# Loading three units of the output weights into the low-part slots of the gate weights

**Profile.** The page is one execution under the profiler, slowest core; times in us unless marked ns, Lnnn a source line. Parts: engine busy times, 40 slices in busy tenths (PEclk is TensorE's granted clock), DMA queues, the critical chain, the costliest instruction groups (busy, mean ns, idle before and its releaser), DMA issues.

```text
span 1177.5 us, 22875 instructions
## 1 busy us (share of the span) xinstructions
PE 1147.6 (97%) x8645; PEld 1127.8 (96%) x8645; DVE 802.6 (68%) x1242; ACT 444.1 (38%) x797; POOL 610.4 (52%) x457
## 2 busy tenths in 40 slices
PE   8999999999998999699999999999999999999997
PEld 7999999999998987699999999999999999999997
DVE  6458999854555237988585858584849585867646
ACT  6444444332343335542423333333333333333313
POOL 2066788304122347566565647474747373737316
PEclk9999999999999999899999999999999999999999
DMA  8411111112154223212121111212121212121134
GB/s 281 128 36 55 36 55 54 37 42 60 38 151 110 97 90 127 72 37 73 37 70 37 48 59 36 71 36 71 36 71 36 71 36 71 36 71 36 55 143 164
DMA packets 102360, 84.53 MB, mean 72 GB/s; under 512 B 2722, under 2 KB 89378, under 8 KB 102298
## 3 DMA queue, kind: packets, MB, share of 16 engines
q1 hardware_dynamic: 102258, 83.68, 22.9%
q10 hardware_dynamic: 48, 0.10, 0.0%
HBM read 72.86 MB, written 11.38 MB: 72 GB/s over the span
## 4 chain that ended last, share of the span: by engine, by line
PE 86%; DVE 5%; POOL 4%; issue 3%; DMA 1%; ACT 1%; DVEq 0%; SPq 0%; POOLq 0%; ACTq 0%
PE ps L410 27%; PE ps L412 27%; PE ps L411 27%; DVE w_ring L1611 1%; POOL o_last L837 1%; POOL h_ring L795 1%; DMA f_raw<-in_w_ffn_in 1%; PE ps L1801 1%; PE ps L1905 1%; POOL st L617 1%; PE ps L1924 1%; DMA gain_pre<-in_norm_mix_pre 1%; PE ps L2031 1%; PE ps L2030 1%; DVE x_lo L1605 0%
## 5 line engine op out<-in xcount | busy, mean ns | idle before, releaser
L1747 DVE TENSOR_TENSOR ffn_acc<-ps,ffn_acc 128x516 f32<-128x516 f32 x264 | 183.7, 696 | 7.9 <-PE ps L412 2.6
L410 PE MATMUL ps<-xn_hi,w_hi 128*128 128x350 f32 (+2 forms) x576 | 187.2, 325 | 1.1 <-DVE xn_lo L1306 1.1
L412 PE MATMUL ps<-xn_lo,w_hi 128*128 128x350 f32 (+2 forms) x576 | 185.2, 322 | 0.0
L411 PE MATMUL ps<-xn_hi,w_lo 128*128 128x350 f32 (+2 forms) x576 | 185.0, 321 | 0.0
L410 PE MATMUL ps<-x_hi,w_ring 128*128 128x256 f32 x616 | 175.2, 284 | 5.9 <-DVE e_s L1625 3.8
L410 PE MATMUL ps<-x,w_ring 128*128 128x260 f32 x616 | 175.4, 285 | 1.6 <-issue 1.2
L411 PE MATMUL ps<-x,w_ring 128*128 128x260 f32 x616 | 175.3, 285 | 0.0
L412 PE MATMUL ps<-x,w_ring 128*128 128x260 f32 x616 | 174.9, 284 | 0.0
L411 PE MATMUL ps<-x_hi,w_ring 128*128 128x256 f32 x616 | 173.9, 282 | 0.0
L412 PE MATMUL ps<-x_lo,w_ring 128*128 128x256 f32 x616 | 173.9, 282 | 0.0
L410 PE MATMUL ps<-act_hi,w_ring 128*128 128x258 f32 x560 | 158.2, 283 | 0.1
(11 more groups left out here) (256 smaller groups left out, 2670.6 us busy)
## 6 DMA issues: line engine op xcount, KB each, us to landing
f_raw<-in_w_ffn_in SPq DMA_DIRECT2D x42, 512.0 KB, 3.9
raw<-in_w_in SPq DMA_DIRECT2D x24, 512.0 KB, 3.8
f_raw<-in_w_ffn_out SPq DMA_DIRECT2D x22, 512.0 KB, 4.1
x_st<-in_x_prompt SPq DMA_DIRECT2D x8, 512.0 KB, 8.2
raw<-in_w_out SPq DMA_DIRECT2D x8, 512.0 KB, 6.4
h_ring<-in_x_prompt SPq DMA_DIRECT2D x8, 512.0 KB, 4.1
h_scratch<-h_ring SPq DMA_DIRECT2D x8, 512.0 KB, 3.1
h_fin<-h_scratch SPq DMA_DIRECT2D x8, 512.0 KB
```

The source lines that it names most:

```text
L410: nc.tensor.matmul(out, hi, mhi, start=first, stop=False, skip_group_check=resumes)
L411: nc.tensor.matmul(out, lo, mhi, start=False, stop=False, skip_group_check=resumes)
L412: return nc.tensor.matmul(out, hi, mlo, start=False, stop=last, skip_group_check=resumes)
L1747: v.tensor_tensor(a, tile_banks(i), a, ALU.add).then_inc(s_acc, 1)
```

**Old kernel.**

- time, median of 3 runs: 1179.01 us (1177.52 to 1179.39)
- span of the profiled execution: 1177.5 us (it has no separate time)
- TensorE busy: 1147.6 us, 97%
- VectorE busy: 802.6 us, 68%
- ScalarE busy: 444.1 us, 38%
- GpSimd busy: 610.4 us, 52%
- TensorE's mean granted clock, as a share of full: 0.993
- chain that ended last: TensorE 86%, VectorE 5%, GpSimd 4%, issue 3%, DMA 1%, ScalarE 1%

**Computes.**

```python
# one layer; prompt (1024 + 16 meta tokens) and 8 samples of one token each
xn = rms_norm(h, n_mix_pre)
q, k, v, g, a, b = split(xn @ w_in)          # w_in: 1024 x 3072
o = retention(rotary(q), rotary(k), v)       # chunks of 128 tokens; samples: S = gamma S + k^T v, o = q S
ret_out = (o * rsqrt(mean(o * o) + EPS)) * silu(g)
conv_out = silu(layer_norm(causal_conv31(a * sigmoid(b))))
mix = concatenate([ret_out, conv_out]) @ w_out      # w_out: 1024 x 1024
h = h + rms_norm(mix, n_mix_post)
gate, up = split(rms_norm(h, n_ffn_pre) @ w_ffn_in)
h = h + rms_norm((silu(gate) * up) @ w_ffn_out, n_ffn_post)
# returned: h of prompt and samples, retention states, last rows of the convolution's input
```

**Modification.** Units 0 to 2 of the output weights are loaded into slots 0 to 2 of `w_lo` (under the name `wo_raw`), each as soon as the gate job that last reads the slot is done, with the issue standing behind the four stores of the states. ScalarE writes their high parts from there in chunk 5, unit 0 ahead of the conversions `conv_hi(0)` and `ret_hi(0)`, units 1 and 2 behind them, and VectorE subtracts in place. Unit 3 is still loaded into `raw`, since `q_spread` lies in slot 3. Units 4 to 6 are loaded into `raw` as soon as the state stores have landed and the earlier unit's high part is written. VectorE's and TensorE's order of work is the same as before.

```diff
+        wo_raw = at("wo_raw", [P, 3, D], C + SLOTS * 4096 + SLOTS * 4096)
...
-            for r in range(SLOTS):
+            for r in range(3):
+                sp.wait_ge(s_job, 3 * N_IN - SLOTS + r + 1)
+                sp.dma_start(wo_raw[:, r, :].rearrange("p (k n) -> p k n", k=KT),
+                             w_out_v[:, :, r * P:(r + 1) * P]).then_inc(raw_in[r], 16)
+            sp.wait_ge(s_state[3], 32)
+            sp.wait_ge(s_os, SLOTS)
+            load_unit(3, w_out_v[:, :, 3 * P:4 * P], N_IN + SLOTS)
+            for r in range(3):
                 sp.wait_ge(s_state[r], 32)
-                sp.wait_ge(s_os, r + 1)
-                load_unit(r, w_out_v[:, :, r * P:(r + 1) * P], N_IN + r + 1)
+                sp.wait_ge(s_whi, N_IN + r + 1)
+                load_unit(r, w_out_v[:, :, (SLOTS + r) * P:(SLOTS + r + 1) * P], N_IN)
             sp.wait_ge(s_R, TILES + 1)
             sp.dma_start(ret_prompt[0, 0].rearrange("h d e -> d h e"), R[:, TILES % 2]).then_inc(s_rp, 16)
-            for r in range(SLOTS):
-                load_unit(r, w_out_v[:, :, (SLOTS + r) * P:(SLOTS + r + 1) * P], N_IN + SLOTS + r + 1)
+            load_unit(3, w_out_v[:, :, 7 * P:8 * P], N_IN + 2 * SLOTS)
...
             def w_split_hi(n):
 
+                src = wo_raw if N_IN <= n < N_IN + 3 else raw
...
-                s.copy(w_hi[:, n % SLOTS, :], raw[:, n % SLOTS, :]).then_inc(s_whi, 1)
+                s.copy(w_hi[:, n % SLOTS, :], src[:, n % SLOTS, :]).then_inc(s_whi, 1)
...
             for n in range(TILES):
                 if n + 1 < TILES:
                     v_tok(n + 1)
-                if n == 6:
-                    w_split_hi(N_IN)
                 if n == 7:
                     w_split_hi(N_IN + 3)
                 if n >= 1:
                     y_silu(n - 1)
-                if n == 6:
-                    w_split_hi(N_IN + 1)
...
                 if n == 6:
                     wo_evac(0)
-                    w_split_hi(N_IN + 2)
...
                 if n == 5:
+                    w_split_hi(N_IN)
                     conv_hi(0)
                     ret_hi(0)
+                    w_split_hi(N_IN + 1)
+                    w_split_hi(N_IN + 2)
...
             def w_split_lo(n):
+                src = wo_raw if N_IN <= n < N_IN + 3 else raw
                 dve.wait_ge(s_whi, n + 1)
-                v.tensor_tensor(w_lo[:, n % SLOTS, :], raw[:, n % SLOTS, :],
+                v.tensor_tensor(w_lo[:, n % SLOTS, :], src[:, n % SLOTS, :],
                                 w_hi[:, n % SLOTS, :].bitcast(F32), ALU.subtract).then_inc(s_wlo, 1)
```

**After the run.** Run time stayed within half a per cent, up by 0.34%.

| | before | after |
|---|---|---|
| time, median of 6 runs each | 1178.38 us (1177.0 to 1179.39) | 1182.51 us (1181.53 to 1184.08) |
| span of the profiled execution | 1177.5 us | 1182.2 us (its own time 1184.08 us) |
| TensorE busy | 1147.6 us | 1147.9 us |
| idle before the first output product | 2.39 us | 5.17 us |

The ratio is 1.0034, with a 95% interval of 1.0025 to 1.0044: slower by about 4.0 us (2.9 to 5.2). TensorE does the same work in the same busy time; what grew is a wait.

The account below looks back on a forecast made before the run. The prediction took TensorE to bound the kernel and added 1.05 us for the split, 0.3 us of waiting and 0.5 us of low clock: 1179.0 + 1.9 = 1180.9 us, 8 times in 10 between 1178.4 and 1183.6.

Parts of the forecast that it names:

- The path: Before the first output product: 2.39 us idle, ended by VectorE's low-part split, traced back to ScalarE's conversions, not the loads.
- The split's own price: ScalarE's split of unit 0, between normalisation and conversions in chunk 5, adds 1.05 us on the path.
- The wait for unit 0: At ScalarE's split: unit 0, issued at 340 us, lands at 346.4, ScalarE free at 346.1; 0.3 us more.
- The low clock: Around the first output product: more time at the lower granted clock, an estimated 0.5 us.
- the bound of 0.2%: Whole kernel: slower by over 0.2% given chance 0.30, within 0.2% 0.62, faster by over 0.2% 0.08.
- The rival that it named: Unit 0, queued behind state stores, lands two microseconds later, shifting the path, longer low clock: 1183 us; no separate chance.

Follow-up runs that it names:

- the place alone: The kernel before, with only ScalarE's split of unit 0 moved ahead of the conversions in chunk 5 and the loads unchanged: 1181.31 us, ratio 1.0042.

**Why the prediction was right in direction and short in size.**

**Main cause.** ScalarE's 1.04 us split of unit 0 was put between the normalisation of chunk 5 and the two conversions of the mix (ScalarE's high parts of the convolution's and the retention's output, of which GpSimd and VectorE then make the low parts), and it waited 1.72 us there for its data. All that follows in order (GpSimd's low part of the convolution, VectorE's low part of the retention output, mask, k scaling, low-part split, first output product) came 2.77 us later, and TensorE's wait grew from 2.39 to 5.17 us. With the split put back behind the conversions and everything else left as changed, the ratio to before was 0.9995 (0.9986 to 1.0005); with that split alone moved ahead in the kernel before, 1.0042 (1.0027 to 1.0058), against 1.0034 (1.0025 to 1.0044) for the whole change.

**The path was right.** The prediction followed it from the row that ended TensorE's wait (VectorE's low-part split) back to ScalarE's conversions, and said that the loads had never been what ended the wait. With loads and both splits of unit 0 moved into idle time, VectorE's included, the wait vanished and the kernel took 0.9975 (0.9965 to 0.9985) of the time before. The early loads under the old order of ScalarE and VectorE (the ratio of 0.9995) gained nothing that can be told from zero.

**The split's own price was right**: 1.05 us foretold, 1.04 measured. With the loads issued ahead of the state stores, so that no wait for data was left, the wait of TensorE was 3.33 us, 0.94 more than before, and the ratio 1.0019 (1.0010 to 1.0028).

**The wait for unit 0 was mis-sized**, and this is the step that failed: 0.3 us foretold, 1.72 measured. The prediction let the data land 6.4 us after the issue, the median of eight loads before, and so took a load that is issued a microsecond earlier for one that lands earlier. Unit 0 was now issued the moment the last of the four state stores (512 KB each) had been issued, and took 7.81 us (339.60 to 347.41 us); the kernel before issues it a microsecond later behind the same stores, at 341.00 us, and there it took 6.7:

```profile
341.00 6.72 SPq L449 DMA_DIRECT2D raw<-in_w_out  x4
```

Counted from the issue of the first store, the data landed after 11.8 us in the kernel after (335.62 to 347.41), and after 11.7 us in the kernel before (335.99 to 347.7) and in the kernel before with the split alone moved ahead (334.86 to 346.6). The earlier issue bought nothing. The median itself was not too low for loads behind the stores: the four loads there took 6.0 to 6.7 us before, the four later ones 4.6 to 7.6, with a median of 6.4 each. Issued some thirteen microseconds ahead of the stores, the three loads took 5.5 to 7.5 us and ScalarE waited for none. The Trainium skill's page "DMA: Bandwidth & Descriptors", section "Queues, rings and completion order", says that each of the transfer engines takes the descriptors of one issuing queue in ring order. The trace agrees in so far as an earlier issue behind the same stores did not land earlier; how the time divides between the queue and the shared bandwidth (263 to 304 GB/s between 342 and 350 us) no run here separates.

**The low clock was a small part of the difference.** The prediction added 0.5 us; in the two profiled executions the first output product took 6.12 us before and 6.44 after, 0.32 more. At full clock it takes 4.5 us (4.50 and 4.52 in two of the runs), so the kernel before already paid most of that price.

**What is left.** Idle time and clock make 3.1 us in the pair of profiles; the measured ratio says 4.0 (2.9 to 5.2). The other kernels are off by as much and to the same side, each set against the one profiled execution of the kernel before (2.39 us of idle time, 6.12 us for the product): with the split behind the conversions the sum is -1.6 us and the ratio -0.6, with the loads ahead of the stores 0.9 and 2.2, with the place alone 3.1 and 4.9, with both splits in idle time -4.0 and -2.9. It would be so if the kernel before were usually about a microsecond faster than the execution of it that was profiled, and an estimate says that it is: in every run that lists both, the time is 1.7 to 1.9 us above the span, which makes 1179.2 to 1179.4 us of that execution's span of 1177.5, the upper end of the six times before (1177.0 to 1179.39, median 1178.38). Two of the others were profiled in executions faster than their own median (1174.92 against 1176.19 us with the split behind the conversions, 1177.62 against 1179.12 with the loads ahead of the stores), which adds to the gap there. The clock of the kernel before may fall behind the wait in only a part of its executions. That a wait of the same length can leave the clock at full was seen with the split behind the conversions (below); that the kernel before does so was not seen, and stays open. In 26 further runs of the kernel before, ten with a mean granted clock of 0.994 took 1177.96 us on average and ten with 0.996 took 1176.38, so its executions do differ by that much with the clock; but the clock of the first 40 us differs between executions too (0.96 and 1.00), and these figures do not say which stretch it was.

As for the whole, 1.9 us was foretold and about 4.0 came: within the range, but over the bound of 0.2% where the prediction gave three chances in ten. The rival that it named, unit 0 landing late behind the stores with the whole path behind it, is what happened: ScalarE's wait was 1.4 us longer than foretold, of the two that the rival allowed. The longer stretch at the low clock that it added was 0.32 us.

**What to carry to other kernels.**

An operation that is moved earlier on an engine's in-order program is paid for by everything behind it there: before moving it, look which of the following operations others wait for, and put it behind those, or into idle time that ends later than its data comes. A load that is issued earlier behind the same stores need not land earlier: here two megabytes of stores stood ahead of it, and the data came 11.7 to 11.8 us after the first of them was issued, whether the load followed 4.0 or 5.0 us behind it. So its landing is better counted from the start of that backlog than from its own issue, and to have it sooner it must be issued ahead of the backlog. And when a late buffer looks like the limit, read what ended the wait: here that was VectorE's order, and only moving VectorE's split as well turned the early loads into a gain.

**What the runs showed of the hardware that was not expected.**

The clock does not always fall after the same wait. With 2.38 us of idle time before the first output product (the split behind the conversions) the granted clock stayed at full, and the product took 4.52 us to its copy; with 2.39 us in the kernel before it fell to the lower level behind the product's start and the product took 6.12 us. The stages of that run, where the kernel before shows 0.81 and 0.50 in the two behind the product's start:

```profile
352.00:354.00 2.00, 1.16 (x7) 1.16 (x8) 2.00 (x3) 0.85 (x3) 0.00 (x0) 1.00 1.21 293
354.00:356.00 2.00, 2.00 (x13) 2.00 (x13) 1.48 (x6) 0.00 (x0) 1.01 (x1) 1.00 0.87 217
```

So a wait of this length costs itself, and in one of these two executions it cost another 1.6 us.

VectorE's low part of the retention output (128x1536) took 3.49 us where GpSimd's operation of the same shape was under way when it began, and ended 1.6 us after GpSimd's end in the kernel after (353.14 and 354.75 us). In chunk 7 of the kernel before, with a shorter overlap (GpSimd from 375.35 us for 3.23 us, until 378.58), the same operation took 2.34 us:

```profile
375.35 3.23 POOL L663 TENSOR_TENSOR mix<-u,mix 128x1536 fp32r<-128x1536 f32 x1
...
377.84 2.34 DVE L1463 TENSOR_TENSOR mix<-gT,mix 128x1536 fp32r<-128x1536 f32 x1 [1.62 <-ACT mix L991]
```

The Trainium skill's page "SBUF — State Buffer" (section "SBUF: two separate sides") says that a VectorE instruction with two SBUF inputs and a GpSimd instruction that reads SBUF share a pair of ports, that whichever starts first holds it for the whole instruction, and that the other blocks. The trace agrees: in each of the two cases VectorE's operation ends 1.6 us after GpSimd's (354.75 less 353.14, and 380.18 less 378.58). TensorE's wait hangs on this operation, so the overlap should cost time on this path; no run took it away.
